# A hybrid decoder trunk on eight cores: third group's scores in strips of the array, later queries split in parts

## The chip, the cores and the metric

One Trainium2 chip with two dies of four cores. The program runs on all 8 cores at once, each with its own share of the sequence. The metric is the device time in microseconds of the slowest core, lower is better. Engines are called TensorE (PE; its weight loads are listed as PEld), VectorE (DVE), ScalarE (ACT), GpSimd (POOL) and SyncE (SP).

## The reference

Two layers on a stream x of 1024 tokens by 1024 channels: first an attention layer, then a Conformer convolution layer. Each has an RMSNorm ahead, another behind, and a gated input embedding. In the attention layer 16 heads of 64 channels have three groups of queries, keys and values each. Group g attends to t - j * dilation, with (window, dilation) = (128, 1), (512, 4), (2048, 16); the three results are mixed by a softmax of their log-sum-exps, which is one softmax over the keys of all groups:

```
proj = h @ w_in
q = apply_rope(qkv[:, :, 0], cos, sin); k = apply_rope(qkv[:, :, 1], cos, sin); v = qkv[:, :, 2]
for g, (window, dilation) in enumerate(WIN_DIL):
    o_g, lse_g = dilated_window_attention(q[:, :, g], k[:, :, g], v[:, :, g], dilation, window // dilation)
wts = softmax(stack(lses), axis=0)
o = sum(wts[..., None] * stack(outs), axis=0)
return (o * silu(z)) @ w_out
```

## The kernel before

Each core computes 128 tokens and 32 ahead of them for the convolution: NQ = 160 queries. Tokens are held by residue modulo 4 (RES = 4, index s), 40 queries each. The heads go in pairs (HPAIRS = 8, index hp). The attention phase is a loop over pairs; the tail (post-norm, embedding, convolution layer) comes after it and is not touched.

**Projections.** A round projects 11 chunks on TensorE (project, lines 487 to 500), in the order of CHUNK_LIST: 0 and 1 are the keys of the third group (block K2), 2 and 3 those of the second (K1), 4 and 5 the queries of the third and second group (Q2, Q1), 6 the keys of the first (K0), 7 its queries (Q0), 8 its values (V0), 9 and 10 the values of the second group (V1). A block of weights is 128 x 1024. Blocks named in SPLIT are taken in three passes of fp32r (three_passes, lines 143 to 147): high part by high part, high by low, low by high. Their high part is made by ScalarE (act_hi, line 187), their low part by GpSimd (lo_part, line 193), in a ring of NW = 3 places; act_hi(n) waits until the products of the block NW places earlier in SPLIT are done:

```
if n >= NW:
    act.wait_ge(self.s_mm, USED[SPLIT[n - NW]])
```

The query blocks are not in SPLIT; they are float32 products of 160 columns with the raw weights (line 499). The raw weights come by SP's queue into a ring of 8 places (load, lines 165 to 177), each freed by the low part of a split block, or by the products of another. Chunks go to three PSUM banks in turn; a chunk waits until the one three back is read.

**Keys and queries.** VectorE multiplies by cosine and sine (turn, lines 954 to 972). GpSimd adds the two parts of keys (rotate, lines 902 to 917); where the group is in IN_PARTS = (0, 2) it makes a high and a low part, three operations (911, 913, 915), else one (917). It does so between the low parts of weights. VectorE finishes the queries (rotate_queries, lines 974 to 994).

**Scores.** For each residue s TensorE makes 80 rows (40 queries of two heads) by 288 + 168 + 256 keys (scores, lines 513 to 525): groups 0 and 2 in three passes, group 1 in float32. Only every fourth key of the 256 of the third group is one that a query may see; a mask drops the others. VectorE adds the mask and takes the maximum (mask_and_max, lines 1013 to 1022), ScalarE the exponent (exps, line 788), VectorE divides (normalise, lines 1024 to 1029). TensorE transposes the 80 rows in six pieces (transpose, lines 527 to 538), ScalarE copies them out scaled, four copies and four of the third group into `deep` (prob_copy, lines 790 to 809), and TensorE multiplies by the values (times_v, lines 540 to 560) for the first two groups, two residues at a time. The third group is finished after the loop.

**Order.** It is written by hand for each engine. TensorE's round hp is: chunk 0, scores(hp-1, 2), chunk 1, scores(hp-1, 3), chunk 2, transpose(hp-1, 0), chunk 3, transpose(hp-1, 1), chunks 4 and 5, times_v(hp-1, 0), chunk 6, transpose(hp-1, 2), chunk 7, transpose(hp-1, 3), chunk 8, times_v(hp-1, 1), chunk 9, scores(hp, 0), chunk 10, scores(hp, 1), with transpositions of values between. times_v(hp-1, 0) waits for the copies of residues 0 and 1 (s_pT). ScalarE's round is lines 859 to 893, GpSimd's 937 to 950, VectorE's 1108 to 1134.

Of the kernel before, what the change touches and what calls it, by code (L numbers as in the profile page):

```python
# [51 lines left out]

NROW = 2 * NQL
NK0 = RES * L0
KX0, KX1, KX2 = 0, NK0, NK0 + L1
NKEY = KX2 + NL
# [11 lines left out]
SUB = 4  # L68
DEEP = NL // SUB
NPAIR = SUB // 2  # L70
NQD = NQL // SUB
# [51 lines left out]
def f(ap):  # L123
    return ap.bitcast(F32)
# [106 lines left out]
def attention(nc, a, keep):  # L231
# [17 lines left out]
    IN_PART_CHUNKS = [c for c in KEY_CHUNKS if CHUNKS[c][1] != 1]  # L249
    NKHI = len(IN_PART_CHUNKS)  # L250
    QSTEPS = 5
# [5 lines left out]
    with ExitStack() as ctx:  # L257
# [3 lines left out]
        places = m.sb("x_or_values_and_prob", [P, max(XSLOTS * SEQ + RES * P + NL, NVT * P + RES * NKEY + 2 * PTW)])  # L261
        x = [places[:, k * SEQ:(k + 1) * SEQ] for k in range(XSLOTS)]
        values = places[:, 0:NVT * P].rearrange("p (t n) -> p t n", n=P)
        at_prob, at_probT = NVT * P, NVT * P + RES * NKEY
        prob = [places[0:NROW, at_prob + s * NKEY:at_prob + (s + 1) * NKEY] for s in range(RES)]
# [13 lines left out]
        IN_PARTS = (0, 2)  # L279
        keys, queries = {}, {}  # L280
        for g, n in enumerate((NK0, RES * L1, SEQ)):
            for table, name, shape in ((keys, "keys", [P, n]), (queries, "queries", [P, RES, NROW])):
                table[g] = [m.sb(f"{name}{g}_{part}", shape, F32R) for part in ("hi", "lo")] if g in IN_PARTS else m.sb(f"{name}{g}", shape)
# [5 lines left out]
        top = [m.sb(f"top{s}", [NROW, 1]) for s in range(RES)]  # L289
        bias = [m.sb(f"bias{s}", [NROW, 1]) for s in range(RES)]  # L290
        den = [m.sb(f"den{s}", [NROW, 1]) for s in range(RES)]
        rstd = m.sb("rstd", [P, SEQ])
        warm = m.sb("warm", [P, 1])

# [40 lines left out]
        s_rot = m.sem("keys_rotated")  # L335
        s_khi = m.sem("keys_hi_and_sum")
# [40 lines left out]
        def qstep(hp, c):  # L377
            return QSTEPS * hp + {2: 0, 1: 2, 0: 3}[CHUNKS[c][1]]

# [35 lines left out]
        def by_sub_residue(ap, c):  # L415

            return ap.rearrange("p (s j m) -> p s m j", m=DEEP, j=SUB) if CHUNKS[c][1] == 2 and c in KEY_CHUNKS else like(ap, c)

# [9 lines left out]
        with nc.Block() as block:  # L428
# [33 lines left out]
            def _(pe):  # L462
# [50 lines left out]
                def scores(hp, s):  # L513
# [4 lines left out]
                    for g, at, k in ((0, KX0, slice(0, NK0)), (1, KX1, slice(s * L1, (s + 1) * L1)), (2, KX2, slice(s * NL, (s + 1) * NL))):  # L518
                        c = S_AT + at
                        out = bank_s[0:NROW, c:c + k.stop - k.start]  # L520
                        if g in IN_PARTS:
                            last = three_passes(pe, out, [part[:, s, :] for part in queries[g]], [part[:, k] for part in keys[g]])
                        else:
                            last = pe.matmul(out, queries[g][:, s, :], keys[g][:, k], start=True, stop=True)
                    last.then_inc(s_sc, 1)

                def transpose(hp, s):
                    at, reader = turn_half(hp, ("p", s))
                    pe.wait_ge(s_norm, 4 * hp + s + 1)
                    pe.wait_ge(*reader)  # L530
# [160 lines left out]
                for hp in range(HPAIRS):  # L691
# [34 lines left out]
                    project(hp, CV + 1)  # L726
                    scores(hp, 0)
# [39 lines left out]
            def _(act):  # L767
# [22 lines left out]
                def prob_copy(hp, s):  # L790
# [11 lines left out]
                    for t in range(NPAIR):  # L802
                        r = NVT + s * NPAIR + t
                        for odd in range(2):
                            rows = slice(odd * DEEP, (odd + 1) * DEEP)
                            source = cols(bank_t[rows, :], at + (NTILE + t) * NROW + 2 * t + odd, (2, NQL), (NQD, SUB))
# [1040 lines left out]
```

## Time and profile before

| | us |
|---|---|
| median of 2 runs | 635.1 (632.97 to 637.23) |
| the profiled execution's own time | 629.98 |
| its span on the slowest core (core 3) | 628.2 |
| spans of the eight cores | 624.1 to 628.2 |

The profile is of one execution, on its slowest core. Times are from the first to the last instruction. PEclk is the clock granted to TensorE as a share of full speed. A busy TensorE is not one at its peak: matmuls overlap, so what counts is the distance between their starts. A group's row says line, engine, operation, output <- inputs, shapes and count.

### The profile page before, as it was taken

To read this page: it belongs to the slowest core of one execution; us is meant where nothing else is said; L and a number is where in the kernel's file an instruction comes from. 1 tells how busy PE (TensorE), PEld (TensorE's weight loads), DVE (VectorE), ACT (ScalarE), POOL (GpSimd) and SP (SyncE) were. 2 spreads that over 40 slices of the span, in tenths; PEclk is the share of its full clock that TensorE was granted. 3 is DMA by queue.
4 is the path that set the end of the run, shared out by engine and by line. 5 is a ranking of instruction groups with operands and counts; after the bars stand their busy time and mean duration, and the time that the engine had idled before them with its cause. 6 is when DMAs were issued, how large, how long until landed. Compare 5 with 4: busy or idle time off the path is not lost. (4 is left out here: it accounts for less than half of the span.)

```text
span 628.2 us, 12218 instructions; the slowest of 8 cores (624.1 to 628.2 us)
## 1 busy us (share of the span) xinstructions
PE 597.8 (95%) x4652; PEld 559.6 (89%) x4652; DVE 391.4 (62%) x928; ACT 272.1 (43%) x683; POOL 244.2 (39%) x245
## 2 busy tenths in 40 slices
PE   2998999999999999999999999999999998998888
PEld 2588989989989989989989989998789988998888
DVE  2848468478478479469469469472654054799533
ACT  4753405424424524424425424327652234689541
POOL 2528426446446445545545545300000010598010
PEclk9999899999999999999999999999999998999999
DMA  8856104503603602701701800725668975687581
GB/s 240 270 151 188 37 1 109 161 2 91 179 1 70 199 1 62 208 1 56 214 1 40 230 1 17 220 71 166 183 194 241 302 207 166 197 238 216 174 249 34
DMA packets 24777, 84.63 MB, mean 135 GB/s; under 512 B 3056, under 2 KB 4752, under 8 KB 24592
## 3 DMA queue, kind: packets, MB, share of 16 engines
q1 hardware_dynamic: 24720, 83.86, 46.6%
q8 instruction: 37, 0.61, 0.4%
q14 instruction: 20, 0.16, 0.1%
HBM read 83.33 MB, written 0.52 MB: 133 GB/s over the span
## 5 line engine op out<-in xcount | busy, mean ns | idle before, releaser
L145 PE MATMUL all_bank_p<-layer_h_hi,all_w_hi 128*128 128x336 f32 (+2 forms) x488 | 169.4, 347 | 13.7 <-DVE layer_h_lo L1064 12.4
L146 PE MATMUL all_bank_p<-layer_h_lo,all_w_hi 128*128 128x336 f32 (+2 forms) x488 | 163.1, 334 | 0.0
L147 PE MATMUL all_bank_p<-layer_h_hi,all_w_lo 128*128 128x336 f32 (+2 forms) x488 | 163.0, 334 | 0.0
L193 POOL TENSOR_TENSOR all_w_lo<-all_w_raw,all_w_hi 128x1024 fp32r<-128x1024 f32 x39 | 92.8, 2380 | 120.0 <-ACT all_w_hi L187 120.0
L145 PEld LDWEIGHTS all_bank_p<-layer_h_hi,all_w_hi 128*128 128x128 f32 x488 | 92.9, 190 | 23.4 <-issue 15.6
L147 PEld LDWEIGHTS all_bank_p<-layer_h_hi,all_w_lo 128*128 128x128 f32 x488 | 92.6, 190 | 6.1
L146 PEld LDWEIGHTS all_bank_p<-layer_h_lo,all_w_hi 128*128 128x128 f32 x488 | 92.9, 190 | 5.0
L788 ACT ACTIVATE at_x_or_values_and_prob<-at_x_or_values_and_prob,at_bias 80x712 f32<-80x712 f32 x32 | 28.5, 892 | 144.8 <-DVE at_bias L1022 144.8
L971 DVE TENSOR_TENSOR at_rope_parts_or_mixed<-all_bank_p,all_sin 64x160 f32<-64x160 f32 (+3 forms) x120 | 70.2, 585 | 1.6
L968 DVE TENSOR_TENSOR at_rope_parts_or_mixed<-all_bank_p,all_cos 128x512 f32<-128x512 f32 (+2 forms) x38 | 28.0, 736 | 43.7 <-PE all_bank_p L147 38.8
L911 POOL TENSOR_TENSOR at_keys_hi<-at_rope_parts_or_mixed 128x512 fp32r<-128x512 f32 (+1 forms) x24 | 26.8, 1118 | 65.9 <-DVE at_rope_parts_or_mixed L971 65.9
L499 PE MATMUL all_bank_p<-all_h_queries,all_w_raw 128*128 128x160 f32 x352 | 50.9, 301 | 0.0
L1574 POOL TENSOR_TENSOR ta_acc<-ta_acc,ta_tap 128x128 f32<-128x128 f32 x85 | 35.5, 456 | 36.2 <-ACT ta_tap L1480 36.1
L499 PEld LDWEIGHTS all_bank_p<-all_h_queries,all_w_raw 128*128 128x128 f32 x352 | 48.3, 190 | 0.0
L800 ACT ACTIVATE at_x_or_values_and_prob<-all_bank_t,at_rstd_of_keys 128x80 f32<-128x80 f32 (+1 forms) x128 | 30.8, 322 | 32.5 <-PE all_bank_t L537 32.2
L187 ACT ACTIVATE all_w_hi<-all_w_raw 128x1024 fp32r<-128x1024 f32 x40 | 42.1, 1053 | 3.4 <-DMA all_w_raw<-w 2.5
L1017 DVE TENSOR_TENSOR at_x_or_values_and_prob<-all_bank_s,layer_mask 80x288 f32<-80x288 f32 x32 | 14.5, 454 | 43.5 <-PE all_bank_s L147 43.0
L1563 POOL MEMSET ta_warm<- 128x1 f32 x1 | 0.1, 98 | 97.4 <-POOLq L428 97.4
L1667 DVE SCALAR_TENSOR_TENSOR all_bank_o<-ta_u,all_chan,all_bank_o 128x128 f32<-128x128 f32 x131 | 35.8, 348 | 0.0
L808 ACT ACTIVATE at_deep_prob<-all_bank_t,at_rstd_of_keys 64x20 f32<-64x20 f32 x128 | 34.8, 272 | 1.2
L1029 DVE TENSOR_SCALAR at_x_or_values_and_prob<-at_x_or_values_and_prob,at_den 80x712 f32<-80x712 f32 x32 | 31.8, 995 | 1.1
L1480 ACT ACTIVATE ta_tap<-ta_u,all_chan 128x128 f32<-128x128 f32 x85 | 30.1, 395 | 0.7 <-POOL ta_acc L1574 0.3
(257 smaller groups left out, 1140.7 us busy)
## 6 DMA issues: line engine op xcount, KB each, us to landing
all_w_raw<-w SPq DMA_DIRECT2D x136, 512.0 KB, 5.6
all_w_raw<-xt SPq DMA_DIRECT2D x8, 512.0 KB, 4.4
at_x_or_values_and_prob<-xk SPq DMA_DIRECT2D x5, 512.0 KB, 9.8
ta_pp_weights<-pw SPq DMA_DIRECT2D x1, 1024.0 KB, 9.2
all_h_queries<-xq SPq DMA_DIRECT2D x1, 640.0 KB, 11.6
all_cos<-xk SPq DMA_DIRECT2D x1, 512.0 KB, 12.2
all_sin<-xk SPq DMA_DIRECT2D x1, 512.0 KB, 12.8
at_deep_prob<-xk SPq DMA_DIRECT2D x1, 512.0 KB, 13.4
```

Source lines behind the costliest of these rows:

```text
L145: pe.matmul(out, lhs[0], rhs[0], start=first, stop=False)
L146: pe.matmul(out, lhs[0], rhs[1], start=False, stop=False)
L147: return pe.matmul(out, lhs[1], rhs[0], start=False, stop=last)
L187: act.activation(self.hi[n % NW][:], self.raw[SPLIT[n] % NRAW][:], ACT.Copy).then_inc(self.s_hi, 1)
L193: eng.tensor_tensor(self.lo[n % NW][:], self.raw[SPLIT[n] % NRAW][:], f(self.hi[n % NW][:]), ALU.subtract).then_inc(self.s_lo, 1)
L499: last = pe.matmul(out[:, 0:NQ], w.whole(i, k), keep.hq[:, k, :], start=k == 0, stop=k == KC - 1)
L800: act.activation(probT[0:rows, s % 2, i * NROW:(i + 1) * NROW], bank_t[0:rows, at + i * NROW:at + (i + 1) * NROW], ACT.Copy, scale=rcol[0: ...
L808: last = act.activation(to, source, ACT.Copy, scale=rcol[rows, r:r + 1])
L971: last = dve.tensor_tensor(by_sub_residue(sin_part[there, 0:n], c), by_age(src[here, 0:n], c), sin[here], ALU.mult)
L1029: dve.tensor_scalar(prob[s][:], prob[s][:], den[s][:], None, ALU.mult).then_inc(s_norm, 1)
L1574: pool.tensor_tensor(sums[n % 2][:], sums[n % 2][:], tap[g % len(tap)][:], ALU.add).then_inc(s_padd, 1)
L1667: dve.scalar_tensor_tensor(dst, src, wk, dst, ALU.mult, ALU.add).then_inc(s_dtap, 1)
```

## The change

The scores of the third group leave scores(). A new third_scores(hp) makes them once per pair ahead of scores(hp, 0): for each residue s of 4, and each residue j of 4 inside it (so each residue of 16), the 20 queries of that residue (10 of two heads) stand in 32 columns of the array (PLACE) and meet their 64 keys only, in float32, at rows 32 j of the bank's second half. The query tables are padded by zeros to 128 columns, and the rows of all scores stand by j. Masks follow; mask_third adds the third group's once per pair. A row now has 520 scores instead of 712. Keys and queries of group 2 are no longer split in parts. The transposition takes 116 rows through a permutation (`order`) that puts them in the old order, in five pieces instead of six; normalise writes the third group's 64 columns twice (prob_twice). Q2, Q1 and Q0 of pairs 1 to 7 are in SPLIT and so taken in three passes, with high and low parts from ScalarE and GpSimd; the ring has four places. rotate_queries writes in the new order; at the start GpSimd fills the padding and the permutation. The diff, cut to its core:

```diff
--- before.py
+++ after.py
@@ -50,10 +50,16 @@
+SUB = 4
+DEEP = NL // SUB
+NQD = NQL // SUB
 NROW = 2 * NQL
+
+PLACE, FILLED = 32, 2 * NQD
+SROW = (SUB - 1) * PLACE + FILLED
...
-NKEY = KX2 + NL
+NKEY = KX2 + DEEP
@@ -99,9 +102,10 @@
-SPLIT = [PER_HP * hp + b for hp in range(HPAIRS) for b in (K2, K1, K0, V0, V1)]
-PER_HP_SPLIT = len(SPLIT) // HPAIRS
-NRAW, NW = 8, 3
+
+FIRST_SPLIT, NEXT_SPLIT = (K2, K1, K0, V0, V1), (K2, Q2, K1, Q1, K0, Q0, V0, V1)
+SPLIT = [PER_HP * hp + b for hp in range(HPAIRS) for b in (NEXT_SPLIT if hp > 0 else FIRST_SPLIT)]
+NRAW, NW = 8, 4
@@ -276,21 +282,23 @@
-        IN_PARTS = (0, 2)
+        IN_PARTS = (0,)
@@ -515,26 +535,38 @@
                     wait(pe, s_mask, n)
-                    for g, at, k in ((0, KX0, slice(0, NK0)), (1, KX1, slice(s * L1, (s + 1) * L1)), (2, KX2, slice(s * NL, (s + 1) * NL))):
...
+                    pe.wait_ge(s_qpad, NQPAD)
+                    hi_lo = [part[:, s, :] for part in queries[0]]
+                    three_passes(pe, bank_s[:, S_AT:S_AT + NK0], hi_lo, [part[:] for part in keys[0]])
+                    last = pe.matmul(bank_s[:, S_AT + KX1:S_AT + KX2], queries[1][:, s, :], keys[1][:, s * L1:(s + 1) * L1], start=True, stop=True)
                     last.then_inc(s_sc, 1)
+
+                def third_scores(hp):
+                    pe.wait_ge(s_rot, NKC * (hp + 1))
+                    pe.wait_ge(s_rotq, NG * (hp + 1))
+                    pe.wait_ge(s_qpad, NQPAD)
+                    wait(pe, s_mask3, hp)
+
+                    for s in range(RES):
+                        for j in range(SUB):
+                            rows = slice(j * PLACE, (j + 1) * PLACE)
+                            at = s * NL + j * DEEP
+                            last = pe.matmul(bank_s[rows, HALF + s * DEEP:HALF + (s + 1) * DEEP], queries[2][:, s, rows], keys[2][:, at:at + DEEP],
+                                             start=True, stop=True)
+                    last.then_inc(s_sc3, 1)
...
-                    square = keep.ident[0:NROW, 0:NROW]
+                    square = order[0:SROW, :]
+
                     for i in range(NTILE):
                         size = min(P, KX2 - i * P)
-                        pe.transpose(bank_t[0:size, at + i * NROW:at + (i + 1) * NROW], prob[s][:, i * P:i * P + size], square)
-                    for t in range(NPAIR):
-                        i = NTILE + t
-                        last = pe.transpose(bank_t[:, at + i * NROW:at + (i + 1) * NROW], prob[s][:, KX2 + t * P:KX2 + (t + 1) * P], square)
+                        pe.transpose(bank_t[0:size, at + i * NROW:at + i * NROW + SROW], prob[s][0:SROW, i * P:i * P + size], square)
+                    last = pe.transpose(bank_t[:, at + NTILE * NROW:at + NTILE * NROW + SROW], prob_twice[s][0:SROW, :], square)
                     last.then_inc(s_tr, 1)
@@ -724,6 +756,7 @@
                     project(hp, CV + 1)
+                    third_scores(hp)
                     scores(hp, 0)
@@ -858,36 +891,41 @@
                 for hp in range(HPAIRS + 1):
                     now, before = hp < HPAIRS, hp > 0
-                    n = PER_HP_SPLIT * hp
+                    n = SPLIT.index(PER_HP * hp) if now else len(SPLIT)
                     if now and before:
-                        w.act_hi(act, n + 2)
+                        w.act_hi(act, n + 3)
                     if before:
                         exps(hp - 1, 2)
                         exps(hp - 1, 3)
+                    if now and before:
+                        w.act_hi(act, n + 4)
+                        w.act_hi(act, n + 5)
...
                         prob_copy(hp - 1, 0)
-                    if now and before:
-                        w.act_hi(act, n + 3)
...
                         prob_copy(hp - 1, 1)
                     if now:
-                        w.act_hi(act, n + 4)
+                        for i in (n + 6, n + 7) if before else (4,):
+                            w.act_hi(act, i)
+                    first_of_next = n + len(NEXT_SPLIT if before else FIRST_SPLIT)
...
                         prob_copy(hp - 1, 2)
+                        w.act_hi(act, first_of_next)
                         prob_copy(hp - 1, 3)
                     if now:
-                        w.act_hi(act, n + 5)
+                        if not before:
+                            w.act_hi(act, first_of_next)
+                        w.act_hi(act, first_of_next + 1)
                         v_copy(hp, 0)
+                        w.act_hi(act, first_of_next + 2)
                         v_copy(hp, 1)
-                        w.act_hi(act, n + 6)
@@ -902,9 +940,11 @@
-                    wait(pool, s_sc, 4 * hp if j > 0 else max(0, 4 * hp - 2))
                     g, to = CHUNKS[c][1], slice(KPLACE[c], KPLACE[c] + SIZES[c])
+                    if g == 2:
+                        wait(pool, s_sc3, hp)
+                    else:
+                        wait(pool, s_sc, 4 * hp)
@@ -934,20 +981,17 @@
+                for hp in range(HPAIRS):
+                    n = SPLIT.index(PER_HP * hp)
+                    low = {2: (n + 4, n + 5), 4: (n + 6, n + 7)} if hp > 0 else {2: (3,), 4: (4,)}
+                    if hp > 0:
+                        w.lo_part(pool, n + 3)
+                    for j in range(NKC):
+                        for i in low.get(j, ()):
+                            w.lo_part(pool, i)
+                        rotate(hp, j)
+                    for i in range(3):
+                        w.lo_part(pool, n + len(NEXT_SPLIT if hp > 0 else FIRST_SPLIT) + i)
@@ -1010,13 +1060,21 @@
+                def mask_third(hp):
+                    dve.wait_ge(s_sc3, hp + 1)
+                    wait(dve, s_tr, 4 * hp)
+                    to = cols(prob[0], KX2, (RES, NKEY + P), (DEEP, 1))
+                    source = bank_s[:, HALF:HALF + RES * DEEP].rearrange("p (s n) -> p s n", s=RES)
+                    dve.tensor_tensor(to, source, keep.mask12[:, L1:].unsqueeze(1).broadcast_to([P, RES, DEEP]), ALU.add).then_inc(s_mask3, 1)
@@ -1026,7 +1084,9 @@
-                    dve.tensor_scalar(prob[s][:], prob[s][:], den[s][:], None, ALU.mult).then_inc(s_norm, 1)
+                    dve.tensor_scalar(prob[s][:, 0:KX2], prob[s][:, 0:KX2], den[s][:], None, ALU.mult)
+                    dve.tensor_scalar(prob_twice[s].rearrange("p (a n) -> p a n", a=2), prob[s][:, KX2:NKEY].unsqueeze(1).broadcast_to([P, 2, DEEP]),
+                                      den[s][:], None, ALU.mult).then_inc(s_norm, 1)
```

## Rows read from the trace of the kernel before

**Rows 1.** The page: busy time of each engine

```profile
PE 597.8 (95%) x4652; PEld 559.6 (89%) x4652; DVE 391.4 (62%) x928; ACT 272.1 (43%) x683; POOL 244.2 (39%) x245
```

**Rows 2.** Busy time by stretch, one round (us and count, then clock, DMA)

```profile
173.52:221.50 47.98, 47.98 (x358) 45.28 (x355) 33.23 (x73) 18.26 (x50) 24.05 (x16) 1.00 0.33 89
```

**Rows 3.** TensorE's waits, 80 to 420 us, then 50 to 80 us

```profile
PE all_bank_o L553 <- issue: 0.2, 1, 0.2
...
PE all_bank_p L145 <- POOL all_w_lo L193: 1.2, 1, 1.2
PE all_bank_o L145 <- POOL all_w_lo L193: 0.7, 1, 0.7
```

**Rows 4.** TensorE's timeline around times_v (start us, us, what, count)

```profile
195.54 4.55 PE L499 MATMUL all_bank_p<-all_h_queries,all_w_raw 128*128 128x160 f32 x32
200.02 0.50 PE L553 MATMUL all_bank_o<-at_x_or_values_and_prob 128*64 128x80 f32 x8
200.35 0.61 PE L559 MATMUL all_bank_o<-at_x_or_values_and_prob 128*64 128x40 f32 x16
...
201.14 0.29 PE L146 MATMUL all_bank_p<-layer_h_lo,all_w_hi 128*128 128x288 f32 x1
201.27 0.29 PE L147 MATMUL all_bank_p<-layer_h_hi,all_w_lo 128*128 128x288 f32 x1
```

**Rows 5.** Timeline of TensorE, 1-column products, narrow windows

```profile
70.55 0.25 PE L623 MATMUL all_bank_o<-all_ident,at_deep_prob 128*128 128x1 f32 x1
...
70.55 0.36 PE L623 MATMUL all_bank_o<-all_ident,at_deep_prob 128*128 128x1 f32 x2
```

**Rows 6.** Weight loads by line and shape (busy us, mean ns)

```profile
L145 PEld LDWEIGHTS all_bank_p<-layer_h_hi,all_w_hi 128*128 128x128 f32 x488 | 92.9, 190 | 23.4 <-issue 15.6 <-DVE at_rope_parts_or_mixed L971 1.4 <-POOL all_w_lo L193 0.6
...
L534 PEld LDWEIGHTS all_bank_t<-all_ident,at_x_or_values_and_prob 80*128 80x128 f32 x96 | 11.0, 141 | 0.3
```

**Rows 7.** TensorE's timeline, one scores() and what follows

```profile
220.11 0.29 PE L145 MATMUL all_bank_s<-at_keys_hi,at_queries_hi 128*80 128x288 f32 x1
...
220.50 0.45 PE L524 MATMUL all_bank_s<-at_keys,at_queries 128*80 128x168 f32 x2
...
220.91 0.28 PE L146 MATMUL all_bank_s<-at_keys_lo,at_queries_hi 128*80 128x256 f32 x1
...
221.15 0.60 PE L510 MATMUL all_bank_t<-all_ident,at_v_turned_in 128*128 128x128 f32 x4
```

**Rows 8.** TensorE's timeline, sum of squares in four strips

```profile
33.44 0.61 PE L598 MATMUL all_bank_o<-at_rstd,all_ones 128*32 128x256 f32 x8
33.87 0.61 PE L598 MATMUL all_bank_o<-all_gated,all_ones 128*32 128x256 f32 x8
```

**Rows 9.** TensorE's timeline, one transpose()

```profile
190.98 0.44 PE L534 MATMUL all_bank_t<-all_ident,at_x_or_values_and_prob 80*128 80x80 f32 x4
191.25 0.30 PE L537 MATMUL all_bank_t<-all_ident,at_x_or_values_and_prob 80*128 80x80 f32 x2
```

**Rows 10.** ScalarE's timeline, copies of residues 0 and 1

```profile
194.86 0.94 ACT L800 ACTIVATE at_x_or_values_and_prob<-all_bank_t,at_rstd_of_keys 128x80 f32<-128x80 f32 x4
...
196.85 1.06 ACT L187 ACTIVATE all_w_hi<-all_w_raw 128x1024 fp32r<-128x1024 f32 x1
197.93 0.97 ACT L800 ACTIVATE at_x_or_values_and_prob<-all_bank_t,at_rstd_of_keys 128x80 f32<-128x80 f32 x4
198.78 1.12 ACT L808 ACTIVATE at_deep_prob<-all_bank_t,at_rstd_of_keys 64x20 f32<-64x20 f32 x4
```

**Rows 11.** GpSimd's groups by line and shape

```profile
L193 POOL TENSOR_TENSOR all_w_lo<-all_w_raw,all_w_hi 128x1024 fp32r<-128x1024 f32 x39 | 92.8, 2380 | 120.0 <-ACT all_w_hi L187 120.0
...
L911 POOL TENSOR_TENSOR at_keys_hi<-at_rope_parts_or_mixed 128x512 fp32r<-128x512 f32 x16 | 20.5, 1281 | 54.6 <-DVE at_rope_parts_or_mixed L971 54.6
```

**Rows 12.** Busy time by stretch (PE, PEld, DVE, ACT, POOL; then clock)

```profile
526.35:530.60 4.25, 1.86 (x14) 1.43 (x12) 2.00 (x5) 3.71 (x9) 0.00 (x0) 1.00 0.50 151
530.60:534.00 3.40, 3.29 (x12) 3.32 (x13) 2.03 (x7) 0.35 (x2) 0.00 (x0) 0.50 0.00 0
```

More of the change, by code:

```diff
@@ L248, in attention @@
     NKC = len(KEY_CHUNKS)
-    IN_PART_CHUNKS = [c for c in KEY_CHUNKS if CHUNKS[c][1] != 1]
+    IN_PART_CHUNKS = [c for c in KEY_CHUNKS if CHUNKS[c][1] == 0]
     NKHI = len(IN_PART_CHUNKS)
-    QSTEPS = 5
+    QSTEPS = 4
     NVC, NVCOPY = 1 + RES, 3
@@ L919, in _ @@
                 pool.memset(keep.ones[:], 1.0).then_inc(s_const, 1)
+                for table in (*map(f, (part[:] for part in queries[0])), queries[1][:], queries[2][:]):
+                    pool.memset(by_place(table)[:, :, FILLED:], 0.0).then_inc(s_qpad, 1)
                 pool.memset(keep.ident[:], 0.0).then_inc(s_ident, 1)
@@ L990, in rotate_queries @@
                         for e in range(2):
-                            at, mine = slice(e * NQL, (e + 1) * NQL), keep.consts[:, 5 + e:6 + e]
-                            last = dve.scalar_tensor_tensor(queries[g][1][:, :, at], like(q_straight, c), mine, f(queries[g][0][:, :, at]),
-                                                            ALU.mult, ALU.subtract)
+                            at, mine = slice(e * NQD, (e + 1) * NQD), keep.consts[:, 5 + e:6 + e]
+                            high, low = (by_place(part[:])[:, :, at] for part in queries[g])
+                            last = dve.scalar_tensor_tensor(low, q_sum, mine, f(high), ALU.mult, ALU.subtract)
                     last.then_inc(s_rotq, 1)
@@ L1129, in _ @@
                         near_copy(hp - 1, 1)
+                    mask_third(hp)
                     mask_and_max(hp, 0)
@@ L1744, in score_mask @@
     own = RES * np.arange(NL)
-    tq = own[ATQ:]
-    by_sub = np.arange(NL).reshape(DEEP, SUB).T.reshape(-1)
+    by_sub = own.reshape(DEEP, SUB).T
     def mask(tk, shift, dilation, reach):
-        d = tq[:, None] - tk[None, :] + shift
-        ok = (d >= 0) & (d <= reach) & (d % dilation == 0) & (tk + start >= 0)[None, :]
-        return np.tile(np.where(ok, np.float32(0), np.float32(NEG)), (2, 1))
-    return (np.concatenate([mask(own[AT0:], shift, 1, 128) for shift in range(RES - 1, -RES, -1)], axis=1),
-            np.concatenate([mask(own[AT1:], 0, 4, 512), mask(own[by_sub], 0, 16, 2048)], axis=1))
+        rows = np.zeros((SUB, PLACE, tk.shape[-1]), np.float32)
+        for j in range(SUB):
+            keys = tk[j] if len(tk) == SUB else tk[0]
+            d = own[ATQ + j::SUB][:, None] - keys[None, :] + shift
+            ok = (d >= 0) & (d <= reach) & (d % dilation == 0) & (keys + start >= 0)[None, :]
+            rows[j, 0:FILLED] = np.tile(np.where(ok, np.float32(0), np.float32(NEG)), (2, 1))
+        return rows.reshape(SUB * PLACE, -1)
+    return (np.concatenate([mask(own[None, AT0:], shift, 1, 128) for shift in range(RES - 1, -RES, -1)], axis=1),
+            np.concatenate([mask(own[None, AT1:], 0, 4, 512), mask(by_sub, 0, 16, 2048)], axis=1))
 def constants(core):
```

85 lines of the change are left out of this document (43 added, 42 removed).

## The prediction

> **What bounds the kernel now.** I read the page first: TensorE is busy for 95% of the span, VectorE for 62%, ScalarE 43%, GpSimd 39% [rows 1]. An average says little over stages with different limits, so the second view is the busy time by stretch: one round of the attention loop (one pair of heads, from its first projection to the next one's) lasts 47.98 us, TensorE is busy for all of it at a granted clock of 1.00, VectorE for 33.2 us, ScalarE 18.3 us, GpSimd 24.1 us [rows 2]. The next round takes 48.00 us. The third view is who TensorE waited for: over the seven rounds from 80 to 420 us only 0.2 us in one place; in the round of the first pair 1.2 and 0.7 us for a low part of weights [rows 3]. So in the loop each us of TensorE's own work is a us of the time, and so is each new wait of it; work of the other three costs nothing until it makes TensorE wait. The chain of waits says nothing against it: the loop is TensorE from end to end.
>
> **Prices on TensorE.** A matmul's duration in the profile (some 300 ns) is its latency; what it takes from the engine is the distance between two starts. A float32 product counts as two records: the 32 of two query blocks fill 195.54 to 200.02 us, 0.140 us each [rows 4], so one block (8 products, 16 records) costs 2.24 us. A pass in fp32r on 288 columns takes 0.13 us (201.14, 201.27) and one on 256 columns 0.12 us (two between 220.91 and 221.15) [rows 4, 7], so 0.45 ns a column. The trace has no fp32r pass on 160 columns. By columns it would be 160 x 0.45 = 0.073 us. But each pass also loads 128 columns of weights. Where nothing is streamed but one column, two such operations still start 0.11 us apart (durations 0.25 for one, 0.36 for two) [rows 5]. That operation is float32; that an fp32r load is no quicker I take from its duration, 190 ns, while the load of a transposition, also 128 columns, shows 141 ns [rows 6]. The low end is 0.073, the high end 0.11; I take 0.11, since its row is the same kind of load.
>
> The Trainium skill, "TensorE: Matmul & The Clock Gate", section "Weight-path perf modes — Fast Weight Load (FWL) and DoubleRow", says that the fast weight load is on where 128 weights are loaded and the type is not FP32. If fp32r counts as another type, loads would be quicker, and the lower of my two prices would hold; that is the first rival below. The 190 ns of the fp32r load in the trace speaks against it.
>
> **Queries of pairs 1 to 7 in three split passes.** Per block 24 passes x 0.11 = 2.64 us in place of 2.24: +0.40 us (at 0.073: 1.75 us, -0.49). There are 21 such blocks. What decides more is where the high parts stand in ScalarE's queue. The ring has four places now, and the block five of SPLIT's order ahead in one round is Q0 (n + 5), whose place is that of Q2 (n + 1). So act_hi(n + 5) waits for the products of Q2, chunk 4 of the round. It is written after exps(hp - 1, 3) and ahead of prob_copy(hp - 1, 0). Before, what stood around the two copies waited for chunks 1 and 3 at the latest. Queued behind the waiting high part are both copies, the high parts of V0 and V1 and copy 2; GpSimd's low part of Q0 and, behind that, the rotation of the second group's keys wait too; TensorE's times_v(hp - 1, 0) waits for the two copies. The durations are in ScalarE's timeline [rows 10]: a high part 1.08 us with its gap, a copy of one residue 1.99 us (194.86 to 196.85) and 2.0 us (197.93 to 199.90). With 0.2 us from the last product to ScalarE and 0.1 us back to TensorE, times_v starts 0.2 + 1.08 + 1.99 + 2.0 + 0.1 = 5.4 us after chunk 4's end. Before it started 200.02 - (195.54 + 2.24) = 2.24 us after it. That is +3.1 us, whatever chunk 5 (Q1) costs inside it: with 2.64 us for chunk 5, TensorE stands for some 2.7 us. Chunks 4 and 7 lie outside and cost +0.40 each. Per pair 0.40 + 3.14 + 0.40 = 3.94 us, for seven pairs **+27.6 us**.
>
> Does the stall eat a later one, or make one? None is there to eat [rows 3]. Behind it: the low part of Q0 ends 1.1 + 2.4 us after chunk 4, before chunk 7; V0's high and low parts follow the copies by 1.1 and 2.4 us, so 9 us after chunk 4, where chunk 8 starts some 13 us after it; V1's 2.4 us later, ahead of chunk 9. Copy 2 and copy 3 follow their transpositions as now. GpSimd gets three more low parts a round at 2.38 us [rows 11] and loses 2 x 2 operations like the 1.28 us of L911: +7.1 - 5.3 = +1.8 us on 24 of 48 us. ScalarE gets 3 x 1.06 us on 18 us. Both are hidden. The raw places of the query blocks are now given back by their low parts, mostly earlier than by their products; SP's queue keeps its order, so no load comes late.
>
> **Third group's scores.** In each scores() the three fp32r passes on 256 columns go, 0.12 us each [rows 7]: -0.36 us, 32 times, **-11.5 us**. The rest (220.11 to 220.50 and the float32 group behind) stays: 128 columns of queries in place of 80 are loaded under streams of 0.13 us. In their place stand 16 float32 products a pair, 32 records of 64 columns on 32 columns of the array. Do four of them run together? In the sum of squares four products in strips of 32 columns, 256 moving columns and two records each, take 0.43 us from one batch of 8 records to the next (33.44, 33.87) [rows 8]: two rounds of 0.22, where one record alone has 256 x 0.87 ns = 0.22. So four do. Here that makes 8 rounds of 64 x 0.87 ns = 0.056, with the issue of four 0.06 us: 0.48 us. Changing to strips and back also costs: times_v takes from 200.02 until the next stage's second pass at 201.14 [rows 4]; less 0.13 for the first pass, and less its own 4 pair rounds at 0.07 and 8 at about 0.055, some 0.3 us are left. So 0.8 us a pair, **+6.4 us** for eight. High end: all 32 one after another, 1.8 us in place of 0.48, +10.6 us more; low end: no change cost, -2.4.
>
> **Transpositions.** Six of 80 moving columns become five of 116. Four take 0.27 us (190.98 to 191.25), 0.068 each [rows 9]; by columns 0.068 x 116 / 80 = 0.098. 5 x 0.098 - 6 x 0.068 = +0.08 us, 32 times, **+2.6 us** (low end 5 x 0.068, -2.2 in all).
>
> **VectorE** has a shorter row for maximum, exponent and product (520 for 712 columns), one more addition per pair, and four operations less for Q2. It has 15 us to spare in a round and its steps come earlier; I cost it at nothing. If its cover were gone it would be a gain: the exponent of residue 3 comes earlier, but behind it now stands the waiting high part. The memsets, the permutation and the wider masks at the start lie under the loads of x, 0.
>
> **First pair.** Its queries stay float32. GpSimd did three operations of 1.28 us for each of two chunks of keys before the first low part; now it does one. So the 1.2 us wait goes and of the 0.7 us one about half stays [rows 3]: **-1.6 us** (between 0 and -1.9).
>
> **Sum.** 27.6 - 11.5 + 6.4 + 2.6 - 1.6 = +23.5 us. The profiled execution took 629.98 us (span 628.2 and 1.8 around it), so that run would be 653.5. The median of the two runs is 635.1, 5 us above it; I put the sum on the median: **658.6 us**, 3.7% slower.
>
> **Rivals.** (1) Narrow split passes run at their columns' pace, 0.073 us. Then chunks 4 and 7 are at -0.49 in place of +0.40; chunk 5 only makes the stall longer. -0.89 x 14 = -12.5: 646.1 us, +1.7%. For it: each wider fp32r form follows its columns; against it: rows 5 and 6. (2) The other side, not slower by anything that can be told: the copies do not come late. Place: ScalarE's queue in each later round; price 3.94 - 3 x 0.40 = 2.74 us a round, 19.2 in all: 639.4 us, +0.7%, which is no change. It decides at whether the copies can end within 2.7 us of chunk 4's end; the order of the queue and the count waited for speak against it, and the copies ended only 0.1 us ahead of times_v before the change [rows 4, 10]. If the split passes also run at 0.073 us it is 639.4 - 21 x 0.89 = 620.7 us, faster by 2.3%. (3) The clock. A stall of 2.7 us in each round can cost TensorE its clock: from 526.35 to 530.60 us it was busy for 1.86 us of 4.25, and in the 3.4 us after that the granted clock was 0.50 [rows 12]. A fall costs 3.4 / 2 = 1.7 us; one in each of the seven rounds makes 11.9: 670.5 us. Against it, the engine is dense up to the stall and behind it; one or two falls are within my range. (4) The strips do not run together: +10.6, 669.2 us.
>
> **Chances.** Forecast 0.66, with its own range 652 to 667; rival (1) 0.11, (2) 0.06, with fast passes as well 0.04, (3) 0.09, (4) 0.04. About 2% (12.7 us, limits 622.4 and 647.8) is what a measurement of this kernel can tell from no change. Slower: the forecast, (3), (4) and a little of (1), 0.80. Same: most of (1), and (2), 0.15. Faster: 0.05. The range 643 to 674 takes in (1), (3), (4) and leaves (2) and the far ends out.
>
> **What would show it.** In the round's stretch: 51.5 us in place of 48, TensorE idle 2.7 us ahead of L553's line in each later round, released by ScalarE's last copy; on ScalarE a high part right after chunk 4's last product, then the copies. Split passes on 160 columns start 0.11 us apart (0.073: rival 1). The third group's 32 records take about 0.5 us in fours. Scores 0.68 us. PEclk 1.0 through the loop. The forecast is wrong if no wait ahead of times_v shows, or if query passes stand at 0.07 us.

## The result, and the profile after

The changed kernel takes 666.4 us (median of 11 runs, 664.1 to 680.3), the kernel before 632.3 us in the runs beside it. The ratio is 1.054, with a 95% interval of 1.050 to 1.058: slower. Forecast were 658.6 us, 1.037 times the base of 635.1 us. The direction and most of the size came from where I had put them; a third of the loss did not. Three of the eleven runs, 678.8 us and above, were in a slower state of the chip, and the ratio leaves them out. The profiled execution took 671.33 us, with a span of 669.5 us.

The page of the kernel after: busy times, and the granted clock of TensorE in 40 slices.

```profile
PE 624.9 (93%) x4948; PEld 586.4 (88%) x4948; DVE 394.3 (59%) x952; ACT 287.8 (43%) x704; POOL 249.3 (37%) x241
...
PEclk9999898998997998999999799799999999999878
```

TensorE has 27 us more of busy time than in [rows 1], but a smaller share: it does more, and it also stands. The digits of 7 and 8 in the attention phase (slices 5 to 28) are the second thing to see: the clock falls there again and again, and I had forecast none. The last three digits are another matter, told below.

Who TensorE waited for, 80 to 420 us of the kernel after (in all, times, longest):

```profile
PE all_bank_o L585 <- issue: 15.0, 6, 2.7
```

Against [rows 3] that is one new wait, at times_v of the first two residues, in every later round (six; the seventh lies behind 420 us). The waits of the first pair for low parts are gone.

Rounds by stretch, core 4 of the kernel after (us; busy time of PE, PEld, DVE, ACT, POOL; granted clock, DMA share, GB/s):

```profile
125.95:177.48 51.53, 49.09 (x397) 46.21 (x395) 33.71 (x76) 20.58 (x53) 25.61 (x15) 1.00 0.28 83
177.48:230.54 53.06, 50.62 (x398) 47.75 (x395) 33.86 (x76) 20.58 (x53) 25.60 (x15) 0.97 0.27 80
230.54:284.97 54.43, 51.98 (x397) 49.09 (x395) 33.72 (x76) 20.57 (x53) 25.56 (x15) 0.94 0.26 78
```

The same program makes three lengths of a round. Where the clock stays at its upper level, 2.4 GHz, the round takes 51.53 us against 47.98 [rows 2]; I had forecast 51.5. Where it falls to the lower one, 1.2 GHz, for one stretch of 3.4 us, the round takes 53.06 us, where it falls for two, 54.43 us. Of the 56 later rounds of the eight cores four are free of a fall (two on core 0, one each on cores 4 and 5). Core 2, the slowest, has a fall in each of its seven, as cores 1, 3, 6 and 7 have.

That core 2 is the slowest isn't due to the rounds alone. Core 7 ran as long at the lower clock in them (34 us each) and is as far at 614.4 us. The rest of the program, core 2 first, then core 7 (columns as above):

```profile
614.40:669.50 55.10, 49.26 (x353) 48.40 (x352) 19.29 (x58) 17.78 (x46) 3.08 (x7) 0.79 0.44 132
614.40:661.50 47.10, 40.42 (x339) 39.71 (x338) 17.57 (x52) 17.55 (x45) 1.82 (x4) 0.96 0.47 144
```

From 615 to 648 us core 2 was granted 0.81, and core 3 too; the other six cores were not. It costs these two 8 us in the tail, which the change doesn't touch, and is why this execution took longer than the median: the next slowest, core 1, ended at 663.6.

TensorE's timeline on core 2 after, from the query blocks to behind times_v (start us, us, what, count, idle before):

```profile
201.12 0.32 PE L149 MATMUL all_bank_p<-layer_h_hi,all_w_hi 128*128 128x160 f32 x1
...
203.73 0.28 PE L151 MATMUL all_bank_p<-layer_h_hi,all_w_lo 128*128 128x160 f32 x1
203.84 0.28 PE L149 MATMUL all_bank_p<-layer_h_hi,all_w_hi 128*128 128x160 f32 x1
203.96 0.28 PE L150 MATMUL all_bank_p<-layer_h_lo,all_w_hi 128*128 128x160 f32 x1
...
206.41 0.28 PE L151 MATMUL all_bank_p<-layer_h_hi,all_w_lo 128*128 128x160 f32 x1
209.14 0.80 PE L585 MATMUL all_bank_o<-at_x_or_values_and_prob 128*64 128x80 f32 x8 [2.46 <-issue]
209.70 1.05 PE L591 MATMUL all_bank_o<-at_x_or_values_and_prob 128*64 128x40 f32 x16
```

Passes on 160 columns start 0.11 us apart (203.84, 203.96). Chunk 4 ends and chunk 5 starts at 203.84; chunk 5's last pass starts at 206.41, and then the engine is idle for 2.46 us until times_v. The first part of times_v now takes 0.56 us (209.14 to 209.70) where it took 0.33 [rows 4]: the clock has just fallen. Core 2 by stretch (columns as above), the standing and what follows:

```profile
206.60:209.10 2.50, 0.09 (x1) 0.00 (x0) 2.37 (x8) 2.40 (x11) 2.50 (x3) 0.93 0.28 36
209.14:212.50 3.36, 3.36 (x31) 3.28 (x32) 0.93 (x3) 1.93 (x2) 2.47 (x2) 0.50 0.34 137
212.50:215.90 3.40, 3.40 (x17) 3.40 (x17) 0.00 (x0) 0.00 (x0) 2.41 (x2) 0.55 0.50 154
```

After 2.5 us of standing, 6.8 us are run at half the clock.

ScalarE's timeline on core 2 after, the same stretch:

```profile
200.25 1.05 ACT L191 ACTIVATE all_w_hi<-all_w_raw 128x1024 fp32r<-128x1024 f32 x1
204.11 1.06 ACT L191 ACTIVATE all_w_hi<-all_w_raw 128x1024 fp32r<-128x1024 f32 x1 [2.81 <-PE all_bank_p L151]
205.07 0.95 ACT L833 ACTIVATE at_x_or_values_and_prob<-all_bank_t,at_rstd_of_keys 128x80 f32<-128x80 f32 x4
205.91 1.13 ACT L841 ACTIVATE at_deep_prob<-all_bank_t,at_rstd_of_keys 64x20 f32<-64x20 f32 x4
207.06 0.97 ACT L833 ACTIVATE at_x_or_values_and_prob<-all_bank_t,at_rstd_of_keys 128x80 f32<-128x80 f32 x4
207.92 1.12 ACT L841 ACTIVATE at_deep_prob<-all_bank_t,at_rstd_of_keys 64x20 f32<-64x20 f32 x4
```

This is the chain of the forecast: the high part waits for chunk 4's products and starts 0.27 us after they give way to chunk 5; the copies follow without a gap; times_v starts at 209.14, 5.30 us after chunk 4's end (forecast 5.4). That what they copy was ready earlier is shown by "copies first" below.

TensorE's timeline on core 2 after, the third group's strips, and the following scores():

```profile
227.55 0.32 PE L151 MATMUL all_bank_p<-layer_h_hi,all_w_lo 128*128 128x336 f32 x1
227.80 0.65 PE L554 MATMUL all_bank_s<-at_keys,at_queries 128*32 128x64 f32 x32
228.38 0.40 PE L149 MATMUL all_bank_s<-at_keys_hi,at_queries_hi 128*128 128x288 f32 x1
228.62 0.30 PE L150 MATMUL all_bank_s<-at_keys_lo,at_queries_hi 128*128 128x288 f32 x1
...
239.79 0.29 PE L149 MATMUL all_bank_s<-at_keys_hi,at_queries_hi 128*128 128x288 f32 x1
...
240.48 0.38 PE L530 MATMUL all_bank_t<-all_ident,at_v_turned_in 128*128 128x128 f32 x2
```

From 227.80 to 228.38 the 32 records take 0.58 us. Around them the pass ahead is followed after 0.25 us where its like needs 0.15, and the first pass behind after 0.24 us where 0.13 is usual: 0.1 us on each side. So 0.79 us a pair, forecast 0.8; the records alone were forecast at 0.48, the change of tiling at 0.3. Another scores() takes 0.69 us (239.79 to 240.48), forecast 0.68; before 1.04 [rows 7]. The Trainium skill, "TensorEngine Tiling (Array Packing)", section "Key Properties", says that a change of the tiling mode drains TensorE; with 0.1 us on each side the trace agrees.

### The profile page after: what moved, and what is told of

It is laid out like the page before. It is cut to its first block and busy times, and to the rows that moved or that the text cites. A ratio compares the mean times of both kernels' runs of the same rounds, so it can differ in the third digit from the quotient of the medians.

```text
span 669.5 us, 12956 instructions; the slowest of 8 cores (657.9 to 669.5 us)
## 1 busy us (share of the span) xinstructions
PE 624.9 (93%) x4948; PEld 586.4 (88%) x4948; DVE 394.3 (59%) x952; ACT 287.8 (43%) x704; POOL 249.3 (37%) x241
## 5 line engine op out<-in xcount | busy, mean ns | idle before, releaser
L149 PE MATMUL all_bank_p<-layer_h_hi,all_w_hi 128*128 128x512 f32 (+3 forms) x656 | 221.3, 337 | 12.7 <-DVE layer_h_lo L1124 12.1
L150 PE MATMUL all_bank_p<-layer_h_lo,all_w_hi 128*128 128x512 f32 (+3 forms) x656 | 213.9, 326 | 0.0
L151 PE MATMUL all_bank_p<-layer_h_hi,all_w_lo 128*128 128x512 f32 (+3 forms) x656 | 213.7, 326 | 0.0
L197 POOL TENSOR_TENSOR all_w_lo<-all_w_raw,all_w_hi 128x1024 fp32r<-128x1024 f32 x60 | 142.3, 2384 | 126.2 <-ACT all_w_hi L191 126.2
L149 PEld LDWEIGHTS all_bank_p<-layer_h_hi,all_w_hi 128*128 128x128 f32 x656 | 129.9, 198 | 21.7 <-issue 14.4
L151 PEld LDWEIGHTS all_bank_p<-layer_h_hi,all_w_lo 128*128 128x128 f32 x656 | 129.4, 197 | 6.0
L150 PEld LDWEIGHTS all_bank_p<-layer_h_lo,all_w_hi 128*128 128x128 f32 x656 | 130.0, 198 | 5.1
L957 POOL TENSOR_TENSOR at_keys<-at_rope_parts_or_mixed 128x512 f32<-128x512 f32 (+1 forms) x32 | 34.6, 1093 | 77.4 <-DVE at_rope_parts_or_mixed L1015 77.4
L1087 DVE TENSOR_SCALAR at_x_or_values_and_prob<-at_x_or_values_and_prob,at_den 128x456 f32<-128x456 f32 x32 | 43.3, 1354 | 1.1
L841 ACT ACTIVATE at_deep_prob<-all_bank_t,at_rstd_of_keys 64x20 f32<-64x20 f32 x128 | 34.9, 272 | 1.2
L1390 PE MATMUL all_bank_t<-ta_y,all_w_raw 128*128 128x160 f32 (+1 forms) x192 | 26.6, 297 | 1.6 <-DVE ta_u L1700 1.6
```

What stands on the lines that cost most here:

```text
L149: pe.matmul(out, lhs[0], rhs[0], start=first, stop=False)
L150: pe.matmul(out, lhs[0], rhs[1], start=False, stop=False)
L151: return pe.matmul(out, lhs[1], rhs[0], start=False, stop=last)
L197: eng.tensor_tensor(self.lo[n % NW][:], self.raw[SPLIT[n] % NRAW][:], f(self.hi[n % NW][:]), ALU.subtract).then_inc(self.s_lo, 1)
L841: last = act.activation(to, source, ACT.Copy, scale=rcol[rows, r:r + 1])
L957: pool.tensor_tensor(keys[g][:, to], cos_part, sin_part, ALU.add).then_inc(s_rot, 1)
```

## The experiments

My theory: the loss is (a) the stall that the waiting high part makes, 2.6 us a round, (b) the falls of the clock that this stall causes, 1.5 us for each stretch of 3.4 us, and (c) the dearer query blocks, some 0.5 us each, less (d) what the third group's half saves. The rivals: the falls come from the split passes themselves; the copies would be late even in another order; the strips save nothing.

The runs were made on two chips, the first four kernels (copies first, between copies, stall filled, third group alone) on one, where the kernel before took 630.8 us, the other three on a second one, where it took 639.1 us. So ratios are compared. The kernel after was measured in a session of its own, beside the 632.3 us above. A difference of two ratios is known to some 0.004, 2 to 3 us.

**Copies first.** The one high part is written behind the copies; all else stays.

```diff
-                        w.act_hi(act, n + 5)
...
-                        for i in (n + 6, n + 7) if before else (4,):
+                        for i in (n + 5, n + 6, n + 7) if before else (4,):
```

> The changed kernel with one step moved: ScalarE's high part of Q0, which waits for the products of Q2, stands behind the copies of residues 0 and 1 instead of ahead of them. Theory (the order in ScalarE's queue makes the stall, and the stall makes the clock fall): TensorE's 2.5 us ahead of times_v are gone in all seven later rounds, a round is 51.5 - 2.5 = 49.1 us, no fall of the clock inside the rounds; 666.4 - 7 x 2.45 - about 12 for the clock = 637 us (635 to 640). Rival A (the added work of ScalarE and GpSimd for 21 more split blocks is what TensorE waits for, wherever it stands): the wait comes back at another place, rounds stay above 51 us, 655 to 666 us.

Measured: 632.7 us, ratio 1.004 (1.001 to 1.007), so the time is a little below the 635 to 640 us expected. A round by stretch, core 6 (columns as above, here and in the runs below):

```profile
122.16:171.12 48.96, 48.96 (x398) 46.14 (x395) 33.78 (x76) 20.47 (x53) 25.52 (x15) 1.00 0.31 87
```

TensorE is busy for all of it, the clock is at 1.00 in every round of every core from the second pair on, and each takes 48.95 us: 2.58 us less than the 51.53 of the kernel after in a round without a fall. The order of one instruction is worth 0.050 of the ratio, 31 us, of which 7 x 2.58 = 18 us are the longer rounds without their falls.

**Between copies.** The high part stands between copy 0 and copy 1.

```diff
-                        w.act_hi(act, n + 5)
...
                         prob_copy(hp - 1, 0)
                     if before:
+                        if now:
+                            w.act_hi(act, n + 5)
```

> The same step between the two copies, so that it delays one of them. Theory: times_v can start 0.2 + 1.08 + 2.0 + 0.1 = 3.4 us after chunk 4's end, chunk 5 takes 2.66 of them, so 0.7 us of stall a round, rounds of 49.8 us; a stall that short leaves the clock alone, so 637 + 7 x 0.7 = 642 us. If the clock falls for any wait at this place, it is 642 + 10 to 14 = 652 to 656 us. Rival A: as the changed kernel, 655 to 666 us.

Measured: 643.1 us, ratio 1.020 (1.016 to 1.023). A round of core 0:

```profile
171.43:221.09 49.66, 49.08 (x397) 46.22 (x395) 33.83 (x76) 20.56 (x53) 25.51 (x15) 1.00 0.28 86
```

One copy instead of two behind the wait leaves 0.58 us of standing (49.66 - 49.08) in each round, and the clock stays up in all later rounds of all cores. So the stall goes by the copies queued behind the waiting instruction.

That 643.1 us is near the 642 expected is in part luck. The rounds are 0.7 us longer than with "copies first", 5 us in seven, but the median is 10.4 us higher. The rest comes from the tail: in three of the four runs one pair of cores has a mean clock of 0.973 to 0.980 and ends 5 us or more behind the others; the profiled one is at 0.81 there from 587 to 620 us on core 0. In the fourth run no pair has it, and it took 638.2 us, 5.6 more than "copies first". So 0.58 us of standing costs 0.7 us a round, and no fall.

**Stall filled.** The stall stays, but TensorE runs through it: nine fp32r passes on 512 columns, whose results are thrown away, ahead of times_v.

```diff
+                        wait(pe, s_o, 2 * (hp - 1))
+                        if hp == 1:
+                            pe.wait_ge(s_rcol, 1)
+                        for _ in range(9):
+                            pe.matmul(bank_o[:], h[0][:, 0, 0:P], h[0][:, 0, 0:HALF], start=True, stop=True)
```

> The changed kernel with nine fp32r passes of 512 columns (about 2.1 us, results thrown away, they write the bank that times_v starts anew) between chunk 5 and times_v; the order on ScalarE is the changed kernel's. Theory (the idle stretch lets the clock fall): the wait shrinks to 0.4 us, rounds stay at 51.5 us but the granted clock is 1.00 in them; 666.4 less the 10 to 14 us of clock = 652 to 656 us. Rival B (the clock falls because of what the new round computes, 32-column strips and more fp32r passes, not because of the idle stretch): the falls stay, 664 to 668 us.

Measured: 652.9 us, ratio 1.036 (1.033 to 1.038). A round of core 0:

```profile
227.97:279.44 51.47, 51.15 (x407) 47.70 (x404) 33.77 (x76) 20.57 (x53) 25.67 (x15) 1.00 0.26 83
```

This experiment parts stall and clock. The round is as long as one of the kernel after without a fall (51.53), since times_v still waits for the same copy. But no later round on any core has a fall, and the program is 0.018 of the ratio faster, 11.4 us, by work that is thrown away. The split passes are all there, so they alone don't bring the clock down.

**Third group alone.** The other half of the change is undone: float32 queries, three places, the old orders of ScalarE and GpSimd.

```diff
-FIRST_SPLIT, NEXT_SPLIT = (K2, K1, K0, V0, V1), (K2, Q2, K1, Q1, K0, Q0, V0, V1)
+FIRST_SPLIT, NEXT_SPLIT = (K2, K1, K0, V0, V1), (K2, K1, K0, V0, V1)
...
-NRAW, NW = 8, 4
+NRAW, NW = 8, 3
```

> Only the third group's half of the change: scores in strips, permuted rows, masks, five transpositions; queries are plain float32 products, the ring has three places, the orders of ScalarE and GpSimd are those of the kernel before. Theory by the terms of the prediction: -11.5 + 6.4 + 2.6 - 1.6 = -4.1 us, 628 us against 632.3, ratio 0.993, rounds 47.98 - 1.44 + 0.80 + 0.32 = 47.7 us, no stall, no fall of the clock in them. Rival C (the strips, their change of tiling or the wider rows cost what they save): 632 to 636 us.

Measured: 622.9 us, ratio 0.990 (0.987 to 0.993), below the 628 us expected. It is 1.0% faster than the kernel before, and the interval excludes 1, but the prediction took 2% as the least that counts as a change. Against the changed kernel it is 6% faster. A round of core 0 by stretch, and from its timeline the block Q0 and what follows it:

```profile
166.84:214.35 47.51, 47.51 (x373) 44.60 (x371) 31.89 (x76) 17.61 (x50) 18.56 (x12) 1.00 0.28 90
```

```profile
197.35 2.35 PE L519 MATMUL all_bank_p<-all_h_queries,all_w_raw 128*128 128x160 f32 x16
199.54 0.36 PE L568 MATMUL all_bank_t<-at_rows_in_order,at_x_or_values_and_prob 116*128 116x116 f32 x2
```

A float32 block takes 2.19 us (197.35 to 199.54); 24 passes at 0.111 take 2.66. The difference, 0.48, three times, is the difference of the rounds: 48.95 - 47.51 = 1.44 us. So the three-pass form costs more than the float32 one here, by 22%. Against the round before (47.98) the third group's half gives 0.47 us.

The opposite half, the split queries on the kernel before, wasn't run; their price is read from the difference between "copies first" and this run.

**Half the columns.** On "copies first": a query block streams 80 of its 160 columns. This leaves out the queries of two of the four residues. It asks what paces the passes.

```diff
+                            if CHUNKS[c][0] == "Q":
+                                moving = [cols(part[:, k, :], ATQ, (2, NL), (NQL, 1)) for part in h]
+                                to = out[:, 0:2 * NQL].rearrange("p (a b) -> p a b", a=2)
```

> On the kernel with the copies first: every split query block streams 80 columns (two residues) instead of 160, with the same 24 weight loads; the queries of the other two residues are left out (their place holds old values). Theory (a split pass of 160 columns is paced by its load of 128 weights, 0.11 us): the passes still start 0.11 us apart, rounds stay at 48.95 us, the time at 632.7 us (within 1 us). Rival (paced by columns or by a cost per column): 80 x 0.45 = 0.036 us or, in proportion to 0.11, 0.055 us; 21 x 24 x 0.055 = 28 us less, 605 us.

Measured: 665.4 us, ratio 1.042 (1.037 to 1.046). Both expectations of the time missed. The runs of this and of the next two kernels come from the second chip. From the timeline of core 2 two passes on 80 columns, then three of its rounds by stretch:

```profile
146.70 0.28 PE L149 MATMUL all_bank_p<-layer_h_hi,all_w_hi 128*128 128x80 f32 x1
146.81 0.28 PE L150 MATMUL all_bank_p<-layer_h_lo,all_w_hi 128*128 128x80 f32 x1
```

```profile
125.33:174.30 48.97, 48.97 (x398) 46.17 (x395) 33.76 (x76) 20.46 (x53) 25.47 (x15) 1.00 0.27 87
174.30:226.28 51.98, 51.98 (x398) 49.12 (x395) 33.84 (x76) 20.45 (x53) 25.54 (x15) 0.93 0.27 82
278.35:332.03 53.68, 53.68 (x398) 50.83 (x395) 33.85 (x76) 20.58 (x53) 25.53 (x15) 0.90 0.26 79
```

On what was asked the answer is clear: with half the columns the starts are still 0.11 us apart, and the one round without a fall takes 48.97 us, as with all columns (48.95). So the moving columns don't set the pace. What does is most likely the load of the 128 columns of weights; no run narrowed it, but the trace of the kernel before has one-column products with 72 columns of weights just behind those of [rows 5]:

```profile
70.78 0.27 PE L623 MATMUL all_bank_o<-all_ident,at_deep_prob 128*72 128x1 f32 x2
```

Two take 0.27 us and one 0.20, so they start some 0.06 us apart where those with 128 columns need 0.11. It doesn't hold for every load: the transpositions of [rows 9] load 128 columns too and start 0.068 us apart.

The Trainium skill, "TensorE: Matmul & The Clock Gate", section "Weight-path perf modes — Fast Weight Load (FWL) and DoubleRow", has the fast load on for 128 weights of a type other than FP32. The fp32r passes, 0.11 us apart at 160 and at 80 columns as the float32 products of [rows 5], show nothing of it.

The time came from elsewhere: the clock fell in nearly every round, in stretches of 3.4 to 10.2 us that begin during the two query blocks or right behind them, while TensorE was busy without a gap. So 100% busy in the profile doesn't mean that the clock stays up. With 160 columns it did ("copies first"), but on the other chip; on this one only the rounds of "strips one by one" show dense rounds without a fall, with float32 queries. So that the 80 columns are the cause is likely and not shown.

The same can be seen once in every kernel of this document, the one before too: on each core the clock falls between 68 and 75 us, in the first pair, during some 4.5 us of one-column products or less than 1.5 us behind the last. In all the kernels but the one before, TensorE has no gap on any core from 50 to 80 us. In "third group alone" (core 3) the products run from 65.78 to 70.35 us:

```profile
66.15 0.49 PE L655 MATMUL all_bank_o<-all_ident,at_deep_prob 128*128 128x1 f32 x4
```

```profile
65.00:80.00 15.00, 15.00 (x93) 13.08 (x92) 3.43 (x10) 2.37 (x5) 2.36 (x1) 0.77 0.01 2
```

**Strips one by one.** On "third group alone": the same 32 records, but the four products of one strip follow each other.

```diff
-                    for s in range(RES):
-                        for j in range(SUB):
+                    for j in range(SUB):
+                        for s in range(RES):
```

> On the third group's half alone: the 16 strip products in the order of the strips (four residues s one after another in one strip of 32 columns), the same products otherwise. Theory (the gain needs four strips side by side): the 32 records no longer start in fours; 32 x 0.056 = 1.8 us in place of 0.58 us, +1.2 us a round, eight times, 622.9 + 10 = 633 us: the half would give nothing against the kernel before. Rival (TensorE overlaps them in any order, or their cost is in the change of tiling): 622 to 624 us.

Measured: 637.2 us, ratio 0.997 (0.995 to 0.998), between the two expectations (633 and 622 to 624 us on the first chip, 1.003 and 0.99 as ratios). The rounds take 48.25 us, 0.74 more. The records on TensorE's timeline, core 3:

```profile
210.16 1.39 PE L554 MATMUL all_bank_s<-at_keys,at_queries 128*32 128x64 f32 x32
211.48 0.40 PE L149 MATMUL all_bank_s<-at_keys_hi,at_queries_hi 128*128 128x288 f32 x1
```

They take 1.32 us instead of 0.58, so the four strips of the change do run together, but the gain is by 2.3 and not by 4: one strip alone goes at 1.32 / 32 = 0.041 us a record, not at the 0.056 that the pace of [rows 8] gives for 64 columns (64 x 0.87 ns). By that the expectation was too large.

**The wait alone.** On "third group alone": no split query and no added high part, only ScalarE's wait for chunk 4 ahead of the copies.

```diff
+                    if now and before:
+                        act.wait_ge(w.s_mm, USED[PER_HP * hp + Q2])
```

> On the third group's half alone: one wait added, ScalarE waits for the products of chunk 4 ahead of the copies of residues 0 and 1, in seven rounds. No work is added. Theory (order on ScalarE and the clock that follows it): times_v starts 5.4 us after chunk 4's end where it started 2.2 after it, rounds of 47.5 + 3.1 = 50.6 us, and the clock falls once in nearly every round for 1.4 to 2.9 us more: 622.9 + 22 + 10 to 15 = 655 to 660 us, so nearly all of the changed kernel's loss comes back with nothing of its split blocks. Rival (the loss needs the split blocks' work or their fp32r passes): the falls or the stall are absent, 623 to 645 us.

Measured: 667.8 us on the second chip, ratio 1.044 (1.040 to 1.048), against 0.990 without the wait on the first. By the ratio that is 659 us on the first chip, as expected. TensorE's waits on core 0 over 80 to 420 us, and two of its rounds:

```profile
PE all_bank_o L585 <- issue: 21.2, 7, 3.0
```

```profile
176.66:227.38 50.72, 47.69 (x373) 44.73 (x371) 31.88 (x76) 17.73 (x50) 18.55 (x12) 1.00 0.26 84
227.38:280.81 53.43, 50.41 (x374) 47.43 (x371) 31.80 (x76) 17.72 (x50) 18.52 (x12) 0.94 0.22 80
```

3.0 us of standing in each round, 21.2 in all, and the clock falls again in nearly every round: with float32 queries, so the split passes are not needed for it. The dense rounds of "strips one by one", on the same chip, have none. One wait, without a single instruction of work, costs 0.054 of the ratio, as much as the whole change.

## Why the prediction was right, and where it missed

The changed kernel's ratio, taken apart by the runs; 0.01 of it is 6.3 us:

| part | forecast, us | measured, us | from |
|---|---|---|---|
| stall, seven rounds | 7 x 2.74 = 19.2 | 20.0 | stall filled - copies first, 0.0317 |
| split passes | 21 x 0.40 = 8.4 | 9.0 | copies first - third group alone, 0.0142 |
| third group, transpositions, first pair | -4.1 | -6.4 | third group alone, -0.0101 |
| falls of the clock | 0 | 11.4 | after - stall filled, 0.0180 |
| sum | +23.5 | +34.0 | after, 0.0538 |

The measured column adds up by construction. The rounds check it: 7 x 2.58 = 18.1 us for the stall, 7 x 1.44 = 10.1 for the split passes, and 7 x 0.47 and the first pair's 2.2, together 5.5, for the third group.

- **The stall.** Right in place, releaser and size: 5.30 us from chunk 4's end to times_v (5.4), 2.46 us of standing (2.7). "Copies first" and "the wait alone" show it as cause from both sides.
- **The price of a narrow split pass.** Taking 0.11 us from the one-column products [rows 5] was right, and "half the columns" shows that the moving columns don't matter there. The term itself came out at 0.48 us a block for my 0.40: I had 2.24 us for a float32 block from [rows 4], where the last records run into the change to strips; alone it is 2.19.
- **Third group and scores.** 0.69 for 0.68 us. The strips run together. 0.79 for 0.8 is in part luck: the records took 0.58 for 0.48, the change of tiling 0.2 for 0.3. The round was forecast too long: the round of "third group alone" is 0.47 us shorter than before; scores give 4 x 0.35, the strips take 0.79, so some 0.14 is left for the four transpositions together, where I had 0.33. That is a remainder, and not all theirs: ahead of a float32 block one takes 0.50 us for 0.42 before, +0.08 as forecast, ahead of a split pass 0.04 to 0.05 more, so some 0.25 in all; the three float32 blocks have become 0.05 us shorter (4.45 for 4.48 and 2.19 for 2.21), and the last 0.06 I can't place.
- **First pair.** On core 3 both waits of [rows 3] went, and a third of 0.3 us that I had not counted, for low parts of queries; 2.2 us for my 1.6.

```profile
PE all_bank_s L145 <- DVE at_queries_lo L992: 0.3, 1, 0.3
```

- **The clock: the step that failed.** I had priced it well, in rival (3), 1.7 us a fall where 1.5 is measured (53.06 - 51.53), but gave it 0.09, wrote that one or two falls lie within the range, and forecast PEclk 1.0 through the loop. "The engine is dense up to the stall and behind it" was the argument against it, and it does not hold: most rounds have a fall, some of 6.8 us. The row that should have weighed more is [rows 12], a clock at 0.50 after a stretch with some 2.4 us of standing, which is what the forecast itself put into each round. With this at its measured 11.4 us the sum is 34.9 for 34.0. The traces agree: the later rounds have 7 to 11 stretches of 3.4 us at 0.50, by core, 9 on average, which at 1.5 us make some 13 us. So what came true is rival (3), less a little: 1.054 on the prediction's own base of 635.1 us is 669.3, beside its 670.5 and above the 652 to 667 that the forecast had for itself. That 666.4 us lies within that range is owed to the base, which was 2.8 us too high.
- **VectorE, GpSimd, SP.** Nothing of them stands on the path: VectorE has 33.7 us of 51.5, GpSimd 25.6, and no wait of TensorE but the one is there. GpSimd's four dropped operations make 5.1 us, not 5.3; nothing hangs on it.

What stays open is why a given round has a fall of 3.4 us, of 6.8 us or none, though all stand for 2.45 us; the mean is all that the runs give.

## What to carry to other kernels

An instruction that waits for the engine on the critical path should not stand ahead of work that this engine will soon want: look in a changed ring for whom the oldest place belongs to, and put the waiting instruction behind what is ready. Where a forecast contains a stall of TensorE of the size seen here (2.5 us) in each round, a fall of the clock belongs in the sum itself; here it added more than half as much as the standing. And a float32 product split in three passes has a floor: here a pass took no less than 0.11 us however few its columns, 0.33 us for three, while the float32 product took 0.27 us at 160 columns (2.19 / 8). At that pace per column the two would meet at some 195 columns, an estimate from these figures; at 160 the three passes lose.

## What the runs showed of the hardware that I had not expected

- Standing for 2.45 us in each round of 51.5 brought the clock to 0.50 for 3.4 or 6.8 us in most rounds; 0.58 us in each, or 0.32 behind thrown-away passes, never did.
- The clock also fell with TensorE busy without any gap: in nearly all rounds of "half the columns", and once in every kernel around 70 us, at the one-column products.
- In the tail some executions had one pair of cores at a granted clock of 0.81 for tens of us; it made these cores 8 us later in the kernel after.
- Records of 64 columns in one strip of 32 columns run at 0.041 us each, in four strips at 0.018.
